# A decoder layer with 32 experts: the routing tables made in another order, and the expert gathers released later

### What does this kernel compute?

```python
def hmoe(v, w_rg, b_rg, w_re, b_re, w_gate, w_up, w_down):   # v: 1032 x 1024
    g_sel = jnp.argmax(v @ w_rg + b_rg, axis=-1)              # one of 4 groups
    top_v, top_i = lax.top_k(le_sel, 2)                       # 2 of its 8 experts
    eid = (g_sel[:, None] * EXPERTS_PER_GROUP + top_i).reshape(-1)
    ...
    # rows sorted by expert, blocks of rows padded per expert
    def expert_block(args):
        xb, e = args
        return (jax.nn.silu(xb @ w_gate[e]) * (xb @ w_up[e])) @ w_down[e]   # 1024 -> 512 -> 1024
    ...
    return jnp.zeros((T, D), v.dtype).at[tok_s].add(ys)       # gated sum of both experts' rows
```

### What does the change do?

1. In the prefix of counts per token tile, the counts are laid out expert by expert, and one scan (whose factor `keep` is 0 at the first tile of each expert and 1 elsewhere) takes the place of a copy, a memset and nine additions. The scan includes the tile itself, so the triangle has -1 added.
2. `intok` and the scaled `inblk` are made by 18 small ScalarE operations each, not by one VectorE and one GpSimd operation; `inrow` is made in three parts, and the first table's matmuls wait for each part.
3. The second table's matmuls (`idxS`) are issued behind `gate_up` of unit 0 on TensorE.
4. Gather(u+4) waits until `gate_up` of unit u+1 has ended.

```diff
+                step(gp.memset(keep, 1.0))
+                gp.memset(keep[:, 0::NTT], 0.0).then_inc(keep_made, 2)
...
-                gp.wait_ge(vector_once, APART_READY)
-                gp.tensor_tensor(inblk, inblk, tokS[:, :, :].rearrange("p a t -> p (a t)").unsqueeze(2)
-                                 .to_broadcast([P, 2 * NTT, NBLK]), ALU.mult).then_inc(gpsimd_once, 1)
...
                 for u in range(2):
+                    gp.wait_ge(gu_mm, (u + 2) * QW)
                     gather(u + 4, u)
                     scatter(u, u)
                 with gp.Fori(1, pairs) as j:
                     for b in range(2):
+                        gp.wait_ge(gu_mm, (j * 2 + (b + 2)) * QW)
                         gather(j * 2 + (b + 4), b)
                         scatter(j * 2 + b, b)
...
+                act.wait_ge(inblk_made, 1)
+                for n in range(2 * NTT):
+                    act.activation(intok[:, n, :], inblk[:, n, :], ACT.Copy, scale=tokv[:, n % NTT:n % NTT + 1])\
+                        .then_inc(intok_made, 1)
+                act.wait_ge(intok_made, 2 * NTT)
+                for n in range(2 * NTT):
+                    act.activation(inblk[:, n, :], inblk[:, n, :], ACT.Copy, scale=tokS[:, n // NTT, n % NTT:n % NTT + 1])\
+                        .then_inc(places_made, 1)
...
-                pe.wait_ge(vector_once, APART_READY)
                 for n in range(2 * NTT):
+                    if n in (0, 6):
+                        pe.wait_ge(inrow_made, n // 6 + 1)
+                    if n == 12:
+                        pe.wait_ge(vector_once, APART_READY)
+                    pe.wait_ge(intok_made, n + 1)
                     mm = pe.matmul(PS[:, 2, 0:NBLK], inrow[:, n, :], intok[:, n, :], start=(n == 0), stop=(n == 2 * NTT - 1))
...
-                pe.wait_ge(gpsimd_once, PLACES_READY)
-                for n in range(2 * NTT):
-                    mm = pe.matmul(PS[:, 7, 0:NBLK], inrow[:, n, :], inblk[:, n, :], start=(n == 0), stop=(n == 2 * NTT - 1))
-                mm.then_inc(tensor_once, 1)
+                def scatter_places():
+                    pe.wait_ge(places_made, 2 * NTT)
+                    for n in range(2 * NTT):
+                        mm = pe.matmul(PS[:, 7, 0:NBLK], inrow[:, n, :], inblk[:, n, :], start=(n == 0), stop=(n == 2 * NTT - 1))
+                    mm.then_inc(tensor_once, 1)
...
                 gate_up(0, 0)
+                scatter_places()
                 x_turn(1, 0, 1)
...
-                step(ve.tensor_copy(tot, PS[:, 1, 0:NE * NTT].rearrange("p (t e) -> p t e", e=NE)))
-                step(ve.memset(off[:, 0, :], 0.0))
-                for t in range(NT):
-                    step(ve.tensor_tensor(off[:, t + 1, :], off[:, t, :], tot[:, t, :], ALU.add))
+                ve.wait_ge(keep_made, 2)
+                step(ve.tensor_tensor_scan(upto, keep, PS[:, 1, 0:NE * NTT], 0.0, ALU.mult, ALU.add))
...
-                step(ve.tensor_tensor(intok.rearrange("p (a t) q -> p a t q", a=2),
-                                      inblk.rearrange("p (a t) q -> p a t q", a=2), tokv[:, :].unsqueeze(1).unsqueeze(3).to_broadcast([P, 2, NTT, NBLK]),
-                                      ALU.mult))
...
-                ve.tensor_tensor(inrow, rowidx[:, :].unsqueeze(1).to_broadcast([P, 2 * NTT, P]),
-                                 row_of.unsqueeze(2).to_broadcast([P, 2 * NTT, P]), ALU.is_equal).then_inc(vector_once, 1)
+                for n in range(0, 2 * NTT, 6):
+                    ins = ve.tensor_tensor(inrow[:, n:n + 6, :], rowidx[:, :].unsqueeze(1).to_broadcast([P, 6, P]),
+                                           row_of[:, n:n + 6].unsqueeze(2).to_broadcast([P, 6, P]), ALU.is_equal)
+                    ins.then_inc(inrow_made if n + 6 < 2 * NTT else vector_once, 1)
```

More of the change, by code:

```diff
@@ L1483, in build_step @@
         gtmp = [at2(R0 + 2048 + NE * NTT * i, NTT, NE) for i in range(7)]
+        keep = at2(R0 + 2048 + NE * NTT * 6, NE * NTT)
         gon = at(10240, 4 * NTT, EG, base=arena2).rearrange("p (a t) e -> p a t e", a=4)
@@ L1521, in build_step @@
         hb_ready = sem("hb_ready")
+        inblk_made = sem("inblk_made")
+        inrow_made = sem("inrow_made")
+        intok_made = sem("intok_made")
+        places_made = sem("places_made")
+        keep_made = sem("keep_made")
         hth_ready = sem("hth_ready")
@@ L1603, in build_step @@
         gpsimd_once = sem("gpsimd_once")
-        ROWIDX_MADE, PLAN_MADE, XG_ZEROED, AM_READY, PLACES_READY = 1, 2, 3, 5, 6
+        ROWIDX_MADE, PLAN_MADE, XG_ZEROED, AM_READY = 1, 2, 3, 5
         CTL_E = 4 * NBLK
@@ L2198, in _ @@
                 pe.wait_ge(vector_once, RANK_READY)
-                A = gtmp[2].rearrange("p t e -> p (t e)")
+                A = at2(R0 + 2048 + NE * NTT * 2, NE * NTT)
                 pe.matmul(PS[:, 0, 0:NE * NTT], tri[:, :], A, start=True, stop=True)
@@ L2491, in _ @@
                 step(ve.tensor_tensor(gat[:, 1, :], gat[:, 0, :], ed, ALU.mult))
-                step(ve.tensor_tensor(tri[:, :], tri[:, :], ident[:, :], ALU.subtract))
+                step(ve.scalar_tensor_tensor(out=tri[:, :], in0=tri[:, :], scalar=-1.0, in1=ident[:, :],
+                                             op0=ALU.add, op1=ALU.subtract))
                 ve.wait_ge(gpsimd_once, AM_READY)
-                ve.tensor_tensor(gtmp[2], gtmp[0], gtmp[1], ALU.add).then_inc(vector_once, 1)
+                ve.tensor_tensor(at2(R0 + 2048 + NE * NTT * 2, NE, NTT).rearrange("p e t -> p t e"), gtmp[0], gtmp[1], ALU.add)\
+                    .then_inc(vector_once, 1)
                 ve.wait_ge(tensor_once, RANK_MM)
-                tot, rank, off = gtmp[2], gtmp[3], gtmp[4]
+                rank, upto = gtmp[3], at2(R0 + 2048 + NE * NTT * 4, NE * NTT)
                 ovm = at2(R0 + 2048 + NE * NTT * 4, 2 * NTT, NE)
                 both = at2(R0 + 2048, 2 * NTT, NE)
-                step(ve.tensor_copy(tot, PS[:, 1, 0:NE * NTT].rearrange("p (t e) -> p t e", e=NE)))
-                step(ve.memset(off[:, 0, :], 0.0))
-                for t in range(NT):
-                    step(ve.tensor_tensor(off[:, t + 1, :], off[:, t, :], tot[:, t, :], ALU.add))
+                ve.wait_ge(keep_made, 2)
+                step(ve.tensor_tensor_scan(upto, keep, PS[:, 1, 0:NE * NTT], 0.0, ALU.mult, ALU.add))
+                upto = upto.rearrange("p (e t) -> p t e", t=NTT)
                 n_e, nov, bend, bstart, onesE, spare = [cnt[:, i, :] for i in range(6)]
-                step(ve.tensor_tensor(n_e, off[:, NT, :], tot[:, NT, :], ALU.add))
-                step(ve.tensor_tensor(rank, off, PS[:, 0, 0:NE * NTT].rearrange("p (t e) -> p t e", e=NE), ALU.add))
+                step(ve.tensor_tensor(rank, upto, PS[:, 0, 0:NE * NTT].rearrange("p (e t) -> p t e", t=NTT), ALU.add))
                 ROUND = 1.5 * 2.0 ** 23 * CAP
-                step(ve.tensor_scalar(n_e, n_e, 1.0, -1.0 - (CAP - 1) / 2, ALU.max, ALU.add))
+                step(ve.tensor_scalar(n_e, upto[:, NT, :], 1.0, -1.0 - (CAP - 1) / 2, ALU.max, ALU.add))
                 step(ve.tensor_scalar(n_e, n_e, ROUND, None, ALU.add))
@@ L2551, in _ @@
                 ve.wait_ge(v_stored, 16 * NTT)
-                step(ve.scalar_tensor_tensor(out=inblk, in0=qidx[:, :].unsqueeze(1).to_broadcast([P, 2 * NTT, NBLK]),
+                ins = (ve.scalar_tensor_tensor(out=inblk, in0=qidx[:, :].unsqueeze(1).to_broadcast([P, 2 * NTT, NBLK]),
                                              scalar=float(CAP), in1=start_of.unsqueeze(2).to_broadcast([P, 2 * NTT, NBLK]),
                                              op0=ALU.mult, op1=ALU.is_equal))
-                step(ve.tensor_tensor(intok.rearrange("p (a t) q -> p a t q", a=2),
-                                      inblk.rearrange("p (a t) q -> p a t q", a=2), tokv[:, :].unsqueeze(1).unsqueeze(3).to_broadcast([P, 2, NTT, NBLK]),
-                                      ALU.mult))
+                ins.then_inc(inblk_made, 1)
                 ve.wait_ge(gpsimd_once, ROWIDX_MADE)
-                ve.tensor_tensor(inrow, rowidx[:, :].unsqueeze(1).to_broadcast([P, 2 * NTT, P]),
-                                 row_of.unsqueeze(2).to_broadcast([P, 2 * NTT, P]), ALU.is_equal).then_inc(vector_once, 1)
+                for n in range(0, 2 * NTT, 6):
+                    ins = ve.tensor_tensor(inrow[:, n:n + 6, :], rowidx[:, :].unsqueeze(1).to_broadcast([P, 6, P]),
+                                           row_of[:, n:n + 6].unsqueeze(2).to_broadcast([P, 6, P]), ALU.is_equal)
+                    ins.then_inc(inrow_made if n + 6 < 2 * NTT else vector_once, 1)
                 step(ve.tensor_scalar(bend, bend, 1.0 / CAP, 1.0, ALU.mult, ALU.add))
```

### What did one profiled run look like?

How to read it: one execution, slowest core, us unless ns; L and a number is a source line. 1 busy time by engine, 2 the same in 40 slices (tenths; PEclk the granted TensorE clock), 3 DMA queues, 4 the chain that set the end, 5 groups by cost and what they waited for, 6 DMA issues and landing times.

```text
span 1507.2 us, 38516 instructions
## 1 busy us (share of the span) xinstructions
PE 1363.4 (90%) x13685; PEld 1031.4 (68%) x13685; DVE 970.6 (64%) x1720; ACT 572.8 (38%) x886; POOL 285.8 (19%) x325
## 2 busy tenths in 40 slices
PE   4799999999999999799999968998899899999963
PEld 3688989998888888578588865555455455555421
DVE  6656563858999999888677774554444453451648
ACT  4322331535566555832122003343333243241532
POOL 5000002211000000200000013443344333433310
PEclk9899999999999999899999989999999999999987
DMA  9666414644433333942323767999999999979783
GB/s 293 194 240 238 159 42 142 217 161 121 132 124 114 114 114 112 337 147 75 114 63 109 294 264 311 368 414 411 411 416 409 406 387 402 388 307 415 291 301 150
DMA packets 145044, 365.90 MB, mean 243 GB/s; under 512 B 16072, under 2 KB 94976, under 8 KB 117192
## 3 DMA queue, kind: packets, MB, share of 16 engines
q1 hardware_dynamic: 126072, 308.72, 54.7%
q0 software_dynamic: 18320, 54.08, 10.0%
q10 hardware_dynamic: 576, 2.10, 0.5%
HBM read 324.06 MB, written 45.63 MB: 245 GB/s over the span
## 4 chain that ended last, share of the span: by engine, by line
PE 30%; DMA 16%; DVE 7%; issue 3%; SPq 1%; DVEq 1%; ACT 1%; ACTq 0%; POOLq 0%
DMA ring<-in_w_up_dram 14%; PE PS L2092 10%; PE PS L2240 9%; PE PS L2258 5%; PE PS L2249 1%; DVE big L2310 1%; PE PS L2158 1%; PE PS L2123 1%; DMA ring<-in_w_down_dram 1%; DVE ring L2711 1%; PE PS L2228 1%; DVE ring L2716 1%; DVE ring L2725 1%; DMA arena<-v_d,icur 1%; PE PS L2115 1%
## 5 line engine op out<-in xcount | busy, mean ns | idle before, releaser
L939 PE MATMUL PS<-big 128*128 128x344 f32 x2592 | 424.6, 324 | 1.7 <-DVE big L1192 1.7
L939 PEld LDWEIGHTS PS<-big 128*128 128x128 f32 x2592 | 413.5, 190 | 10.4 <-issue 6.7
L2240 PE MATMUL PS<-ring,arena 128*32 128x256 f32 x5248 | 306.5, 386 | 0.5 <-DVE arena L2597 0.5
L2240 PEld LDWEIGHTS PS<-ring,arena 128*32 128x32 f32 x5248 | 164.0, 111 | 117.9 <-issue 19.0
L2258 PE MATMUL PS<-ring,arena 128*32 128x256 f32 x2624 | 157.1, 380 | 2.5 <-DVE arena L2609 1.0
L2020 ACT ACTIVATE ring<-ring 128x1024 f32 x124 | 124.0, 1049 | 92.4 <-PE PS L2240 52.9
L1859 POOL DMA_INDIRECT f_d<-arena,scur x82 | 102.9, 1255 | 285.5 <-ACT arena L2000 217.7
L2597 DVE COPY arena<-PS 128x256 f32<-128x256 f32 x82 | 34.8, 425 | 176.5 <-PE PS L2228 125.8
L2258 PEld LDWEIGHTS PS<-ring,arena 128*32 128x32 f32 x2624 | 82.2, 110 | 65.4 <-DVE arena L2609 13.6
L2653 DVE COPY ring<-ring 128x4096 f32 x31 | 71.0, 2291 | 56.9 <-PE PS L2258 56.6
L1851 POOL DMA_INDIRECT arena<-v_d,icur x84 | 95.0, 1131 | 57.4 <-DVE icur L2613 31.8
(11 more groups left out here) (475 smaller groups left out, 1898.0 us busy)
## 6 DMA issues: line engine op xcount, KB each, us to landing
ring<-in_w_gate_dram SPq DMA_DIRECT2D x32, 2048.0 KB, 8.8
ring<-in_w_up_dram SPq DMA_DIRECT2D x32, 2048.0 KB, 14.7
ring<-in_w_down_dram SPq DMA_DIRECT2D x32, 2048.0 KB, 7.5
arena<-in_w_ada_dram SPq DMA_DIRECT2D x16, 1024.0 KB, 6.5
arena<-in_w_in_dram SPq DMA_DIRECT2D x20, 512.0 KB, 7.8
upper<-in_w_ada_dram SPq DMA_DIRECT2D x8, 1024.0 KB, 11.5
upper<-in_w_in_dram SPq DMA_DIRECT2D x16, 512.0 KB, 3.8
arena<-acs_d SPq DMA_DIRECT2D x8, 1024.0 KB, 4.7
```

The source lines that it names most:

```text
L939: mm = pe.matmul(PS[:, 3 * b + a, 0:CU], wss[b][:, i, k, :], us[:, j, k, a * CU:(a + 1) * CU], start=(k == 0 and (i, j) == PARTS[0]), stop ...
L2240: mm = pe.matmul(PS[32 * g:32 * g + 32, 3, 0:FH], xT[b][:, c, CAP * q:CAP * q + CAP], wcur[:, w:w + FH], start=(q == 0 and c == 0), stop=( ...
```

### How long did it take before?

| what | value |
|---|---|
| median time, three runs | 1510.05 us |
| profiled execution, its own time | 1508.85 us |
| its span | 1507.2 us |
| TensorE matmul busy | 1363.4 us (90%) |
| VectorE busy | 970.6 us (64%) |
| ScalarE busy | 572.8 us (38%) |
| GpSimd busy | 285.8 us (19%) |
| granted TensorE clock, 900 to 904 us / 904 to 912 us | 0.69 / 1.00 |
| DMA share and rate, 950 to 1200 us | 1.01 to 1.02, 410 to 418 GB/s |
| DMA share and rate, 1200 to 1300 / 1300 to 1350 us | 0.96, 389 / 0.83, 334 GB/s |
| scan on VectorE, 128x1056 f32, mean | 2358 ns |
| TensorE's waits for gathers, 900 to 1420 us | 3.3 us in 2 times |

### What did the forecast say?

Bound by a TensorE, VectorE and gather chain at loop start, then weight loads to about 1180 us, then TensorE. 6 us won are lost to the later table and stream, net +2, later gathers nearly neutral: 1512 us, range 1506 to 1517.

### Faster or slower?

The kernel needs nearly the same time, 0.48% more.

The changed kernel took 1516.75 us (median; 1509.36 to 1525.27) against 1509.39 us (1504.14 to 1515.21) of the kernel before, timed beside it: ratio 1.0048, 95% interval 1.0036 to 1.0061, or 7.2 us more (5.4 to 9.2).

A forecast was written before the change was run, and what follows sets the result against it.

The forecast's parts named there:

- VectorE waits for the table, so that what it does behind it comes later: Start of expert loop: VectorE still waits for the second table, ending at 911.4 not 909.4, before unit 1's copy and turn.
- the indices come 6 us earlier and unit 0 starts at 903.4: End of routing: first indices about 6 us earlier, first gather issued near 900 us, unit 0's gate/up near 903.4, not 910.1.
- an estimate of 0.7: Ahead of the loop: one scan, estimated at 0.7 us, replaces eight prefix additions of 1.77 us.
- The forecast's other way: Start of loop: clock stays up, load under the gather is lighter, 4 us of the earlier start survive, 1506 us.
- the gather of unit 3 leaves 1.5 to 3 us later and the weight stream moves with it, net 2 us: Start of loop: this gather leaves 1.5 to 3 us later, the stream resuming at 947 moves too; 6 us won lost.
- 1 to 2 us more if TensorE's clock falls: Start of loop: addition to the second table's end at 911.4 if TensorE's clock falls while waiting for the gather.
- The 0.5 us that VectorE was to save behind the table: Start of loop: VectorE's work behind the second table, 2.50 us of copies among it, starts about 0.5 us sooner after its end.
- the later gathers are nearly neutral: In the loop: a gather goes from 1105.8 to 1106.9, 7.9 us ahead of its transpose instead of 9; at most a few waits.

### Why was the prediction right on the side and too small in size?

The prediction forecast 1512 us, 2 us more than before, in a range of 1506 to 1517; the changed kernel took 1516.75 us, 7.2 us more than the kernel timed beside it. That the range held is in part luck: the time lies 0.25 us inside its end, and the range did not reckon with the late gather told of below. Nor was the side called with confidence: slower by over 0.2%, which came, had a chance of 0.38, and a change within 0.2% had 0.39.

**The main cause** is the second table's matmuls moved behind `gate_up` of unit 0. With that move alone in the old kernel the time rose by 8.3 us (5.7 to 11.0); with the table alone put back in the changed kernel the time was that of the kernel before (ratio 0.9996, 0.9982 to 1.001). Read from the traces by the transpose of unit 3, the move costs 9.0 us in the old kernel and 6.1 in the changed one (from 2.9 ahead of the kernel before to 3.2 behind). In the old kernel the table's old place cost at most 0.3 us: TensorE worked on it while the first gather was on its way, and with the table moved TensorE stood idle for 3.68 us in that place and unit 0 started at 910.13 us as before. (In the changed kernel the old place does hold unit 0 up, by 3.1 us in the traces, where the table waits 1.6 us for ScalarE's factors; the kernel is faster with it all the same.) Behind unit 0 the table is in the way of VectorE, which waits for it before it copies the up weights of unit 1, hands over unit 1's rows and releases the gather of unit 3.

**That VectorE waits for the table, so that what it does behind it comes later: right.** With VectorE's copy put ahead of that wait, and the table still behind `gate_up`, unit 1 started 1.1 us behind the end of the table instead of 6.4, and the time fell from 7.2 us over the kernel before to 1.2 us (-1.2 to +3.6). The trace shows the first; the size of the second stands in the timed runs alone, since the one trace of that kernel lost most of the gain again later in the loop.

**That the indices come 6 us earlier and unit 0 starts at 903.4: right.** It started at 904.63, in an execution whose first VectorE instruction behind the counting matmuls came 0.7 us later than in that of the kernel before. The scan took 0.75 us against an estimate of 0.7. The Trainium skill, "DVE: opcode table, instruction layouts, handler registers and perf-mode slots", section "Datapath and trigger behaviour", says that the scan runs at half throughput; the traces agree: between the scans of 288 and 1056 columns (0.75 and 2.36 us) a column took 2.1 ns, and between VectorE's additions and products of 288 and 1872 columns (0.46 and 2.11 us) 1.04 ns. The forecast's other way, in which the clock stays up and the kernel gains, did not come: the clock fell behind both waits.

**That the gather of unit 3 leaves 1.5 to 3 us later and the weight stream moves with it, net 2 us: the term that was too small, by a path that it had partly wrong.** The stream resumed 3.9 us later (950.93 against 947.00), 3.2 us when counted from the first instruction behind the counts. `gate_up` of unit 0 took 5.14 us, 3.7 and the "1 to 2 us more if TensorE's clock falls" that the sum allowed for: it did fall, after 4.0 us of waiting, to 0.54 of full speed. The 0.5 us that VectorE was to save behind the table were 0.2 (916.81 - 913.96 = 2.85 us, against 3.07 before). And the prediction had left out the second wait: for 5.27 us TensorE had nothing to do until VectorE handed over unit 1 (before, it waited 2.19 us there, for a gather), and `gate_up` of unit 1 then took 5.83 us instead of 3.66, at a granted clock of 0.50. That slow `gate_up`, and not the gather of unit 3, carried the delay on: the gather left at 920.55 instead of 916.20, but unit 3's transpose, which had waited 1.13 us for it before, did not wait for it any more. The Trainium skill, "TensorE: Matmul & The Clock Gate", section "What's actually happening", has 1.2 GHz for an idle and 2.4 GHz for a busy TensorE; the trace agrees, 0.50 and 1.00 in the stretches behind and away from the waits.

**That the later gathers are nearly neutral: right.** Alone in the old kernel they gave a ratio of 0.9996 (0.9982 to 1.0009), although they cut the lead of a gather over its transpose from 9.0 to some 7 us (forecast: 7.9).

**What the prediction had not: one gather that starts near 1285 us and lands late.** In the traces of all eight kernels (the one before, the changed one and six variants) GpSimd pauses for some 3 us ahead of the 114th gather or scatter of the loop, a scatter, and the next gather is made while VectorE copies down weights. In the changed kernel and the four made from it (table put back, gather waits out, both, VectorE's copy put ahead) that gather landed some 8.6 us behind its start, its transpose waited for it, and TensorE took 28.4 to 28.8 us from its 57th to its 61st `x_turn`. In the kernel before and the two made from it (the moved table alone, the gather waits alone) the transpose did not wait, and the same stretch took 24.3 us. So the late gather cost 4.2 to 4.6 us in each trace that has it.

How it becomes late can be read from the eight traces. The scatter behind the pause starts 1.4 us ahead of VectorE's copy in all of them. In the three kernels without the late gather it takes 1.08 us, so that the gather starts 0.05 us ahead of the copy and is ready 0.1 us behind the copy's end, at the issue of a 2 MB down load. In the other five the scatter takes 1.57 us, so that the gather starts 0.4 us into the copy and is ready 0.9 us behind its end, 0.7 us behind that issue. This holds beyond the one place: every gather or scatter that began under such a copy (over 200 in the eight traces) ended 0.88 to 0.92 us behind the copy's end, and those that began ahead of one ended either within its first half microsecond or 0.11 to 0.13 us behind its end. The Trainium skill, "SBUF — State Buffer", section "SBUF: two separate sides", says that a VectorE copy of this kind locks GpSimd out of their common port while it should write the descriptors of its transfers; the traces agree, 2.75 us beside a 2.30 us copy against a median of 1.02 without one, and no gather or scatter that began under a copy ended before it.

The late gather is not the work of the gather waits: with these taken out it is there, with these alone it is not. So it goes with the rest of the change, the scan, the ScalarE factors and the three-part left table, and in the traces it eats what that part gains: the rest brings unit 3's transpose forward by 0.8 us (table and gathers both undone) to 2.9 (only the table undone) and loses over 4 later. The timed runs of these two gave +1.5 us (-0.6 to +3.6) and -0.6 (-2.7 to +1.5).

**What stays open.** Why the scatter behind the pause took half a microsecond more in five kernels was not found, nor what the pause is. That the landing turns on which of gather and down load comes first is read from one trace of each kernel and was not tried by itself. What the late gather costs on average is open too. With the copy put ahead, the one trace was 7.4 us longer than that of the kernel before from the counts to its end, and the timed difference was 1.2 us; so the late gather, or another loss of that trace, need not come in every execution. The times of the changed kernel also spread more than those of the kernel before (standard deviation 4.1 against 2.5 us, 32 runs each), as they would if it came in some executions only; that is argued and was not tried.

### What carries over to other kernels?

Work that fills a wait for a transfer can be free where it stands; before moving it behind the first useful work, ask what will fill the wait then, and which engine's program waits for the moved result in the middle of other work. Here one wait for a table that is needed later held up a copy, a transpose and a gather which did not need it, and moving the copy ahead of the wait gave back 6 of 7.2 us in the timed runs. When an idle stretch of TensorE grows, price the matmuls behind it at the clock that the trace shows after such stretches, not at their usual duration: here 5.8 us and not 3.7.

### What did the hardware show that I had not expected?

A matmul group that took 3.66 us took 5.1 to 5.8 after waits of 4 to 5 us, so that a wait cost up to 2.2 us more than itself. GpSimd paused at the same transfer in every trace, for 3.2 us by the chain of waits of the changed kernel, with nothing that the profile shows to wait for. Beside VectorE's 2.3 us copies of down weights it mattered on which side of the copy's start a gather began: 0.05 us ahead of it the gather was ready 0.1 us behind the copy's end, 0.4 us into it 0.9 us behind. And a gather that became ready at the issue of a 2 MB weight load held up nobody, while one ready 0.7 us behind it cost TensorE 2.69 us and then 1.2 us of lowered clock.
